# Two-block network, second block: VectorE's side work placed one group sooner, attention values per 128 queries

## The edit

Side work of `vec_epi` now stands in `beside`, called with g + 1 behind the eviction of group g, so each piece comes one group sooner. `norm.renew`, which rescales x in layer 0, goes from group 1 to group 5, and the two tiles it keeps until then are taken from `v` instead of `o`. In attention, values are multiplied per step (128 queries) from a `pt` of four rotating step buffers, three steps behind the scores, instead of per head from two head buffers.

```diff
--- before.py
+++ after.py
@@ -968,7 +968,7 @@
                     if kind is Late and g == 0:
                         eng.wait_ge(norm.ready, 1)
                     vec_epi(eng, g, s, sums)
-                    if kind is Late and g == 1:
+                    if kind is Late and g == 5:
                         norm.renew(eng)
                     g += 1
                 if base + i + SPLIT < split_to:
@@ -2767,6 +2767,9 @@
             ins.then_inc(evicted, 1)
             eng.wait_ge(evicted, g + 1)
             eng.sem_inc(banks_free, 1)
+            beside(eng, g + 1)
+
+        def beside(eng, g):
             if g == 1:
                 eng.wait_ge(loaded, 128)
                 for i in (0, 1):
@@ -2898,7 +2901,7 @@
                         mm = eng.transpose(ps[1 + h % 2][:, j * P:(j + 1) * P], dv[:, h, j * P:(j + 1) * P], k.ident)
                     mm.then_inc(dvturned, 1)
 
-        return act_epi, vec_epi, pool_epi, ([o[:, i, :] for i in (2, 3, 0, 1)], ps[2:4]), None, pe_more, sync_more
+        return act_epi, vec_epi, pool_epi, ([o[:, 2, :], o[:, 3, :], v[:, 0, :], v[:, 1, :]], ps[2:4]), None, pe_more, sync_more
 
     products(nc, k, ph, f"in2{l}", slots, {"h": (k.ring.hi, k.ring.lo)}, 36, lambda eng, own, base, s, q: None, epilogue,
              norm)
@@ -2921,7 +2924,7 @@
     att = o[:, 2:6, :].rearrange("p h (b t) -> p h b t", b=4)
     neg_lam, gain = small[:, 8:9], small[:, 9:13]
     m, nm, rs, rr = (small[:, 64 + 4 * i:68 + 4 * i].rearrange("p (n e) -> p n e", n=2) for i in range(4))
-    (scored, maxed, nm_ready, exp_done, inv_done, c_done, second, combined, turned, copied, o_made, squared, logged,
+    (scored, maxed, nm_ready, exp_done, inv_done, c_done, second, combined, turned, copied, valued, squared, logged,
      inv_ready, normed, y_made, y_squared, y_logged, y_inv, y_scaled, y_done) = ph.open(21)
 
     uses = []
@@ -2944,7 +2947,7 @@
 
     with ExitStack() as ctx:
         prob = ctx.enter_context(nc.sbuf_tensor(f"dif{l}_prob", [P, 3, 2, S], F32))
-        pt = ctx.enter_context(nc.sbuf_tensor(f"dif{l}_pt", [P, 2, 4, S], F32))
+        pt = ctx.enter_context(nc.sbuf_tensor(f"dif{l}_pt", [P, 4, 4, P], F32))
         ps = [ctx.enter_context(nc.psum_tensor(f"dif{l}_ps{i}", [P, 512], F32)) for i in range(4)]
         pp = [ctx.enter_context(nc.psum_tensor(f"dif{l}_pp{i}", [P, 512], F32)) for i in range(2)]
         po = [ctx.enter_context(nc.psum_tensor(f"dif{l}_po{i}", [P, 512], F32)) for i in range(2)]
@@ -3004,16 +3007,17 @@
                     mm = eng.transpose(to[:, j * P:(j + 1) * P], prob[:, n % 3, 0, j * P:(j + 1) * P], k.ident)
                 mm.then_inc(turned, 1)
 
-            def values(h):
-                eng.wait_ge(copied, place["turn", 4 * h + 3] + 1)
-                if h >= 2:
+            def values(n):
+                h, i, w = at(n)
+                eng.wait_ge(copied, place["turn", n] + 1)
+                if i == 3 and h >= 2:
                     eng.wait_ge(normed, h - 1)
-                else:
+                elif i == 3:
                     eng.wait_ge(y_scaled, h + 1)
-                for j in range(4):
-                    mm = eng.matmul(po[h % 2][:, j * P:S], v[:, j, h * P:(h + 1) * P], pt[:, h % 2, j, j * P:S],
-                                    start=(j == 0), stop=(j == 3))
-                mm.then_inc(o_made, 1)
+                for j in range(i + 1):
+                    mm = eng.matmul(po[h % 2][:, i * P:w], v[:, j, h * P:(h + 1) * P], pt[:, n % 4, j, :],
+                                    start=(j == 0), stop=(j == i))
+                mm.then_inc(valued, 1)
 
             for n in range(STEPS + 6):
                 if n < STEPS:
@@ -3028,8 +3032,8 @@
                         to = bank("y", t)
                         eng.wait_ge(y_squared, t + 1)
                         eng.matmul(to[:, :], k.sum64, o[:, 6 + t, :], start=True, stop=True).then_inc(turned, 1)
-                if n >= 6 and n % 4 == 2:
-                    values(n // 4 - 1)
+                for done in (0, 1) if n == 5 else (2, 3) if n == 6 else (n - 3,) if 7 <= n < STEPS + 3 else ():
+                    values(done)
                 if n >= 8 and n % 4 == 0:
                     h = n // 4 - 2
                     to = bank("o", h)
@@ -3066,17 +3070,17 @@
                 if 2 <= n < STEPS + 2:
                     h, i, w = at(n - 2)
                     u = place["turn", n - 2]
-                    if h >= 2 and i == 3:
-                        eng.wait_ge(o_made, h - 1)
+                    if n >= 6:
+                        eng.wait_ge(valued, n - 5)
                     eng.wait_ge(turned, u + 1)
-                    eng.activation(pt[:, h % 2, 0:i + 1, i * P:w], pp[u % 2][:, 0:w].rearrange("p (j q) -> p j q", q=P), ACT.Copy)\
+                    eng.activation(pt[:, (n - 2) % 4, 0:i + 1, :], pp[u % 2][:, 0:w].rearrange("p (j q) -> p j q", q=P), ACT.Copy)\
                        .then_inc(copied, 1)
                 if n == 3:
                     for t in (0, 1):
                         inverse(("y", t), o[:, 6 + t, :], HD, y_logged, y_inv)
                 if n >= 7 and n % 4 == 3:
                     h = n // 4 - 1
-                    eng.wait_ge(o_made, h + 1)
+                    eng.wait_ge(valued, 4 * h + 4)
                     eng.activation(o[:, 2 + h, :], po[h % 2][:, :], ACT.Square).then_inc(squared, 1)
                 if n >= 8 and n % 4 == 0:
                     h = n // 4 - 2
```

## The computation

```python
def pool_mixer(u, w_pool, pool_scale):
    ...
        means.append((c - c_prev) / cnt)          # sliding means, windows 2, 4, 8, 16
    pooled = jnp.stack(means, axis=2) - uf
    mixed = jnp.einsum('bsgc,gcd->bsgd', pooled, w_pool.astype(jnp.float32))
...
def diff_attention(q, k, v, lq1, lk1, lq2, lk2, norm_g, lambda_init):
    ...
    def one_block(args):                          # 128 queries, 4 heads, two maps each
        q_blk, blk = args
        s = jnp.einsum('bqhmd,bkhmd->bhmqk', q_blk, k).astype(f32) * scale
        ...
        p = jax.nn.softmax(s, axis=-1)
        a = p[:, :, 0] - lam * p[:, :, 1]
        return jnp.einsum('bhqk,bkhd->bqhd', a.astype(v.dtype), v)
    ...
    o = rms_norm_2(o, norm_g.reshape(DIFF_HEADS, DIFF_VDIM)) * (1.0 - lambda_init)
...
def gla_mixer(q, k, v, r, g_lr, w_gate2, b_gate, norm_g):
    ...
    att = jnp.where(causal, jnp.einsum('nbhid,nbhjd->nbhij', q_dec, k_inv), 0.0)
    ...
    return (o * jax.nn.silu(r.astype(f32))).astype(r.dtype)
```

## Where the time went without the edit

| | |
|---|---|
| time, median of 3 (lowest to highest) | 3739.47 us (3735.64 to 3740.8) |
| the profiled execution: its own time, its span | 3733.21 us, 3731.5 us |
| busy: TensorE, VectorE, ScalarE, GpSimd | 95%, 49%, 32%, 17% of the span |
| mean granted TensorE clock | 0.978 |
| layer 0, group 3's eviction starts, group 4's | 2531.92 us, 2554.62 us |
| granted clock, 2539 to 2543 us / 2545 to 2555 us | 0.50 / 1.00 |
| granted clock, 2692 to 2698 us | 0.50 |
| layer 0, first matmul of attention, of the output projection | 2632.43 us, 2703.25 us |

### Profiler output for the unedited kernel

One profiled execution on the slowest core, in us unless ns is written; L12 is line 12 of the kernel. 1 busy time (PEld: TensorE's weight loads), 2 busy tenths in 40 slices (PEclk: granted clock), 3 DMA queues, 4 the chain that ended last, 5 costly groups with the idle time before them and its releaser, 6 DMA issues. The chain is left out here.

```text
span 3731.5 us, 52276 instructions
## 1 busy us (share of the span) xinstructions
PE 3531.2 (95%) x22228; PEld 2799.1 (75%) x22228; DVE 1817.6 (49%) x2565; ACT 1182.1 (32%) x1641; POOL 648.8 (17%) x444
## 2 busy tenths in 40 slices
PE   7999998988999999999899899999799999989999
PEld 6888783686888788877368688877488886758887
DVE  5666536745454466653674533344543335363332
ACT  3222324524222322233352422232432223253223
POOL 4202102220202120210213120220022110001112
PEclk9999999999999999999999999999899999999999
DMA  6565321002443355442100333221122322113231
GB/s 201 174 193 168 125 70 36 6 26 80 140 148 120 112 164 187 152 130 69 34 7 15 91 91 107 88 91 57 46 91 93 100 83 90 46 57 98 95 102 57
DMA packets 445212, 358.01 MB, mean 96 GB/s; under 512 B 15990, under 2 KB 441012, under 8 KB 444980
## 3 DMA queue, kind: packets, MB, share of 16 engines
q1 hardware_dynamic: 444980, 354.67, 30.3%
HBM read 350.43 MB, written 2.10 MB: 94 GB/s over the span
## 5 line engine op out<-in xcount | busy, mean ns | idle before, releaser
L570 DVE TENSOR_TENSOR ring_wlo<-ring_raw,ring_whi 128x2048 fp32r<-128x2048 f32 (+4 forms) x270 | 575.4, 2131 | 378.7 <-ACT ring_whi L551 347.2
L551 ACT ACTIVATE ring_whi<-ring_raw 128x2048 fp32r<-128x2048 f32 (+3 forms) x278 | 490.1, 1764 | 630.6 <-PE f_ps L1028 248.1
L1026 PE MATMUL f_ps<-act_hi,ring_whi 128*128 128x512 f32 x1280 | 502.5, 393 | 3.3 <-DVEq L1180 3.3
L1028 PE MATMUL f_ps<-act_hi,ring_wlo 128*128 128x512 f32 x1280 | 498.6, 390 | 0.0
L1027 PE MATMUL f_ps<-act_lo,ring_whi 128*128 128x512 f32 x1280 | 498.2, 389 | 0.0
L1136 POOL TENSOR_TENSOR f_glo<-f_v,f_ghi 128x512 fp32r<-128x512 f32 x88 | 237.5, 2699 | 1052.7 <-ACT f_ghi L1128 1052.7
L1026 PEld LDWEIGHTS f_ps<-act_hi,ring_whi 128*128 128x128 f32 x1280 | 240.4, 188 | 54.0 <-DVEq L1180 5.0
L1028 PEld LDWEIGHTS f_ps<-act_hi,ring_wlo 128*128 128x128 f32 x1280 | 240.3, 188 | 51.0
L1026 PE MATMUL f_ps<-f_ghi,ring_whi 128*128 128x512 f32 x704 | 277.4, 394 | 0.0
L1027 PEld LDWEIGHTS f_ps<-act_lo,ring_whi 128*128 128x128 f32 x1280 | 240.5, 188 | 48.9
L1118 ACT ACTIVATE f_t<-f_ps 128x512 f32<-128x512 f32 x88 | 52.6, 598 | 702.7 <-PE f_ps L1028 656.4
(11 more groups left out here) (559 smaller groups left out, 6065.8 us busy)
## 6 DMA issues: line engine op xcount, KB each, us to landing
ring_raw<-in_w_ff_in SPq DMA_DIRECT2D x176, 512.0 KB, 4.8
f_ada_raw<-in_w_ada SPq DMA_DIRECT2D x128, 512.0 KB, 5.5
ring_raw<-in_w_mlp SPq DMA_DIRECT2D x64, 1024.0 KB, 5.2
ring_raw<-in_w_in SPq DMA_DIRECT2D x42, 1024.0 KB, 5.1
ring_raw<-in_w_ff_out SPq DMA_DIRECT2D x32, 768.0 KB, 4.8
ring_raw<-in_w_ff_out SPq DMA_DIRECT2D x32, 640.0 KB, 4.2
ring_raw<-in_w_out SPq DMA_DIRECT2D x16, 1024.0 KB, 5.6
ada_raw<-in_w_ada SPq DMA_DIRECT2D x16, 512.0 KB, 7.6
```

Of the source, the lines that this page charges most:

```text
L551: eng.activation(self.w_hi[:, i % self.SPLIT, 0:s.nk, 0:w], self.raw[:, i % self.RAW, 0:s.nk, 0:w], ACT.Copy)\
L570: eng.tensor_tensor(self.w_lo[:, i % self.SPLIT, 0:s.nk, 0:w], self.raw[:, i % self.RAW, 0:s.nk, 0:w], self.w_hi[:, i % self.SPLIT, 0:s.nk ...
L1026: eng.matmul(out, wh, o_hi[:, a, :], start=(s.first and q == 0), stop=False)
L1028: return eng.matmul(out, wl, o_hi[:, a, :], start=False, stop=(s.last and q == s.nk - 1))
```

## Forecast, written ahead of the run

TensorE was taken to pace the in-projection, and VectorE fed by TensorE the attention. Gains of 13.4 and 5.2 us made 18.6 a layer, 37 for two: 3739.5 - 37 = 3702 us, range 3694 to 3715.

## Timing with the edit

The edit saved 1.2% of the run time.

The changed kernel takes 3692.66 us (median of 4, 3692.47 to 3695.09) against 3740.14 us (3735.64 to 3743.06) before: 47.5 us less, ratio 0.9875 with a 95% interval of 0.9863 to 0.9888.

The account below looks back on a forecast made before the run.

Parts of the forecast that it names:

- the stop for the masks: In-projection: TensorE stands still 2.2 us for VectorE's masks; starting that work a group sooner was to save 2.2 us a layer.
- VectorE's wait behind a burst of values: Attention loop: VectorE waits 2.41 us for scores behind a head's burst; spreading the values was estimated to save 2.7 us net.
- The stop for pooling: In-projection: removing TensorE's 6.9 us stop, plus 1.8 us on half-clock pooling matmuls and 1.2 us on the next five products.
- The gating moved off the end: In-projection's end: 1.29 us of gating moves from behind the last eviction into the last group, counted as 1.3 us.
- VectorE's rounding of weights ends the attention: Attention's end: of 4.1 us from shortening the last values, only 2.5 counted, as the last normalisation waits for VectorE's rounding.
- the forecast's wait of 1.1 us: Attention loop: the four-block step ahead of the next head's scores was to give about 1.1 us back each time.
- The way to the slower side: In-projection: VectorE waiting ahead of rounding makes TensorE miss weights, adding 44 us, to 3746 us; doubted, slower given 0.02.
- the 5.2 a layer: Attention: total gain forecast per layer, 2.7 us net from spreading values in the loop and 2.5 at the end.

## Review

### Why the change brought 47.5 us and the forecast only 37

Main cause. TensorE stopped in the in-projection of each layer for work of VectorE that was placed a group too late: 6.9 us for the pooling, 2.2 us for the masks. With the work one group sooner both stops are gone, and with them the half clock (1.2 instead of 2.4 GHz) that TensorE was granted behind them; the in-projection fell from 130.4 and 132.2 us to 115.9 and 116.2 and makes 30.4 of the 47 us. With that part of the change alone the kernel took 3704.4 instead of 3738.9 us. The other 16.5 us are the attention's, from 70.8 and 73.7 to 64.0 us. With the old order of the values, a head's all multiplied in one burst, behind the new in-projection it took 73.6 and 69.2 us, and 63.9 and 65.3 us once products whose results nobody reads kept TensorE busy in its waits, so most of them came through TensorE's clock, not through the order of the values as such.

Two steps of the forecast failed. It put the half clock at nothing behind the stop for the masks and at the attention's start; and it took VectorE's wait behind a burst of values as the price of the burst, where it was the price of a burst at half clock.

Point by point:

- The stop for pooling, its matmuls at half clock and the slow products behind them were forecast at 6.9 + 1.8 + 1.2 = 9.9 us a layer. Measured 9.73 and 9.35. With unread products filling the stop and nothing moved, the pooling matmuls took 1.93 instead of 3.68 us. Right, in size and mechanism.
- The stop for the masks was put at 2.2 us, its own length. Measured 3.89 and 5.32: this term was mis-sized. The forecast priced the half clock behind the first stop and forgot it behind the second, where the key-value products and transposes fell from 1.67 and 1.97 us to 0.99 and 1.09, and in layer 1 products of the next group ran slowly too, at a granted clock of 0.50 for some 7 us. With only the attention changed, the same stop was once followed by a clock of 1.00, and the stretch was then 2.7 us longer than without the stop. So 0.5 us of the surplus is there without the half clock, and 1.2 and 2.6 us are the clock's; how much it takes differs from execution to execution.
- The gating moved off the end: forecast 1.3, measured 0.84 and 1.33 between the last eviction and the attention's first matmul.
- VectorE's rounding of weights ends the attention: forecast 2.5 us there. The last normalisation came 8.12 and 7.59 us behind the one before it, now 5.48 in both layers, that is 2.6 and 2.1. It starts at 2683.67, when the rounding that began at 2678.86 ends after 4.89. Right, but here too the last burst's 4.64 us were half clock: with the burst left as it was and TensorE kept busy, it took 2.42 us in layer 0 and the distance was 5.90 us, so 2.2 of the 2.6 us could be had through the clock alone. The Trainium skill, "TensorE: Matmul & The Clock Gate", in the section on the array's architectural detail, says that VectorE takes its instructions strictly in order; by that rule the normalisation waits for rounding it doesn't need, and the trace agrees: it starts where the rounding ends, without idle time.
- In the attention's loop the forecast took the wait for scores behind a burst (2.41 us) as the cost of the burst and gave spreading 2.7 us net. The size came out near, 2.6 us in layer 0 and 3.3 in layer 1 (what is left of 6.81 and 9.69 without the end and the start), but the mechanism failed, so the near size is luck. (Its own parts, waits of 2.7, 2.4 and 0.7 less three times 1.1, give 2.5.) The three waits stood behind bursts of 3.24, 3.85 and 2.32 us that do the same products. With the attention of before and unread products in TensorE's waits the bursts took 2.32 us, VectorE's wait behind one 0.66, the round of one head's four steps 11.27 and the attention 63.9 and 65.3 us; with the values spread and the same filling 11.69 and 63.8. At full clock spreading lengthens a round by 0.4 us: it puts the forecast's wait of 1.1 us, which did come, in place of one of 0.7. It pays because six of the eight bursts of before ran wholly or partly at half clock, for 3.2 to 4.6 us.
- The attention's start was in no term. From the stage's first matmul to the transposes behind which the first burst stood it took 25.4 and 28.2 us before and 23.9 after, 1.6 and 4.3 less. That too is clock, and it comes with the in-projection's part of the change. Behind the in-projection of before, after which TensorE stands idle for 3.08 us, the stretch took 25.4 to 31.0 us in six layers of three runs, with the values spread (26.6 and 25.4) or not; behind the new one, with a wait of 2.2 or 1.8 us, 23.8 to 24.3 us in nine layers of ten and 25.6 in one, again with either order. In the slow cases the first scores ran at half clock, up to 2.08 instead of 1.13 us.
- The forecast read layer 0 and doubled it. Layer 1 ran the same code with more of it at half clock (0.84 against 0.87 in the attention) and had 4.4 us more to give back.
- The way to the slower side, TensorE short of weights because VectorE waits ahead of its rounding, did not come: VectorE waited 1.74 us for the exponentials, and the evictions of full groups stay 10.9 to 13.0 us apart.

The sum was thus short by what the stop for the masks cost beyond its length (1.7 + 3.1 us) and by what the attention gained over the 5.2 a layer (1.6 + 4.5 us), most of it clock: 10.9 us in all, less 1.2 us for terms that were slightly too large: 9.7 us, which is 46.9 - 37.2.

The Trainium skill, in the same page's section on what is actually happening in the clock gate, states that TensorE's clock is halved by default and activity releases it, and that how many matmuls are slow varies from run to run. The rows agree: the attention of before, with unchanged code, took 69.2 to 76.2 us in the stages traced here, with bursts of 2.3 or 4.6 us.

What stays open is why the clock holds better when the values are spread. TensorE's waits in the loop are shorter then (the longest 1.5 instead of 4.2 us), and filling the waits had the same effect; but with the attention's part alone, spread as it is, the stage still took 67.6 and 68.1 us at clocks of 0.88 and 0.86. Of the 3.6 and 4.0 us above 64.0, 2.7 and 1.5 us lie in the first stretch, behind the in-projection's stop; the other 0.9 and 2.5 us lie behind it, and what made the clock fall there no run shows.

### What to carry to other kernels

A stop of TensorE costs more than its length: look at the durations and the granted clock of the matmuls behind it, for every stop and not only for the longest, and in every layer that runs the same code. Before rearranging products to remove a wait, put unread products into the wait: if the stage shortens as much, the clock was the cost and not the order. Side work of an engine that another one waits for belongs as far ahead of the wait as its inputs allow, and on VectorE, which here did its rounding of 4.89 us before the normalisation that the next stage needed, nothing that isn't urgent belongs ahead of the last step of a stage. Read a cost of the clock from more than one layer or execution: the attention's unchanged code took anything from 69 to 76 us.

### What the runs showed of the hardware that was not expected

- Unread matmuls made the kernel faster: eight products of 128x512 a layer in two stops saved 7.2 us, eight a layer in the attention's waits 9.6 us by the medians and 6.4 us by the ratios to the kernel before.
- At full clock the values of a head cost 2.40 us as twenty records of 128 columns and 2.32 us as eight of up to 512.
- The attention of before, behind the new in-projection, ran at a mean granted clock of 0.78 and 0.90; with its waits (the longest 4.2 us, the others up to its last values 1.7 us or shorter) filled it was 1.00 and 0.97.
- The clock fell without a long wait ahead of it: in layer 0 of the kernel before it was 1.00 from 2661 to 2670 us and 0.50 from 2671 to 2674, and TensorE's waits in between were 0.40, 0.42 and 1.50 us.
